# Gated linear attention: 16-wide score products of the meta tokens at each level, or one fp32 product per head with three key blocks

## What was changed

The scores among the 16 meta tokens are no longer built up through the units i = 0 to 4. Queries 14 and 15 against keys 0 to 13 are given by the decay of the keys up to token 14, which two scans per head make (`ko`); three versions of the two queries (`qv`) cover what lies before, after and between them. In unit i = 8 one pair of fp32 products with `km` (three blocks of keys: for the meta tokens, the first 128 and the second 128) and the last six columns of the meta tokens with all others gives these scores and the meta keys' rows of both tiles; the 16x128 pairs of the units 8 and 9 go. VectorE fills `qv` and `km` and adds up the versions under a mask made once on GpSimd. The pair that had 16 columns on the right in unit 8 now has 128.

```diff
@@ -238,6 +239,12 @@
         at_r = sb("at_r", [P, T], F32R, at=M + 18 * TB)
         v_r = sb("v_r", [P, D], F32R, at=zone + 48 * TB)
         vm = sb("vm", [META, 2, P], at=lmask_at + 7 * P * 2)
+
+        VERS, QV0 = 3, META - 6
+        qv = sb("qv", [P, 2 * GLA_HEADS, 2 * VERS], at=lmask_at + 7 * P * 2 + 2 * P * 4)
+        qv_mask = sb("qv_mask", [META, 2 * VERS], at=lmask_at + 7 * P * 2 + 2 * P * 4 + 16 * GLA_HEADS * VERS)
+        km = sb("km", [P, 9 * META], at=tail_at)
+        ko = sb("ko", [P, 2, 2, META], at=tail_at + 9 * META * 4)
         kc = sb("kc", [P, 2, 2, T], at=M + 14 * TB)
 
         MT = max(PARTS)
...
@@ -275,7 +282,7 @@
             pads ml_sel ml_c ml_cbk ml_ln ml_nm ml_en ml_cols ml_colc ml_cb ml_scores ml_x_done ml_w_done ml_pn ml_used
             ml_ptdone ml_ptcopied ml_pv ml_stored ml_normed ml_made po_sq po_sum po_ss po_rt po_gate
             gu_mm gu_x gu_neg gu_ln gu_min b_done gl_kc gl_km gl_up gl_g gl_cp gl_pv gl_stored
-            lmask_done out_done out_evac out_sent sel_done""".split()
+            lmask_done qv_mask_done out_done out_evac out_sent sel_done""".split()
         for n in all_sems:
             S(n)
 
...
@@ -1519,7 +1535,32 @@
 
             def gla():
                 dve.wait_ge(S("lmask_done"), 14)
+                dve.wait_ge(S("qv_mask_done"), 1)
                 dve.wait_ge(S("pads"), 5)
+                V.memset(km[:, :], 0.0)
+
+                def meta_start(hd, a, lq, lk):
+
+                    o = ko[:, hd % 2, :, :]
+                    V.tensor_copy(qv[:, 2 * hd:2 * hd + 2, 2:4], lq[:, :, Q0:META])
+                    for j in range(2):
+                        V.tensor_tensor_scan(o[:, j, 0:Q0 - 1][:, ::-1], a[0][:, j, 1:Q0][:, ::-1], ones[:, 0:Q0 - 1], 1.0,
+                                             ALU.mult, ALU.mult)
+                    link(V.tensor_copy(o[:, :, Q0 - 1:META], lk[:, :, Q0 - 1:META]))
+                    V.tensor_tensor(o[:, :, 0:Q0 - 1], o[:, :, 0:Q0 - 1], lk[:, :, 0:Q0 - 1], ALU.mult)
+
+                def meta_rows(hd, rq, lk):
+
+                    if hd:
+                        dve.wait_ge(S("gl_g"), units.index((hd - 1, NL - 1)) + 1)
+                    V.tensor_copy(rq[:, :, QV0:META], qv[:, 2 * hd:2 * hd + 2, :])
+                    V.tensor_copy(km[:, 0:2 * META].rearrange("p (j s) -> p j s", s=META), ko[:, hd % 2, :, :])
+                    V.tensor_copy(km[:, 2 * META:4 * META].rearrange("p (j s) -> p j s", s=META), lk[:, :, 0:META])
+
+                def tile_total(a):
+
+                    r = a[:, :, META + P - 1:META + P]
+                    return bass.AP(r.tensor, r.offset, [list(v) for v in r.ap[:-1]] + [[0, META]])
 
                 def step(n):
 
...
@@ -1533,19 +1574,18 @@
                         dve.wait_ge(S("b_done"), hd + 1)
                         if hd >= 2:
                             dve.wait_ge(S("gl_g"), units.index((hd - 2, NL)) + 1)
+                        meta_start(hd, a, lq, lk)
                         link(V.tensor_tensor(rq, lq, a[0], ALU.mult))
-                        V.tensor_tensor(lq, lq, a[1], ALU.mult).then_inc(S("gl_up"), 1)
+                        link(V.tensor_tensor(lq, lq, a[1], ALU.mult))
+                        V.tensor_copy(qv[:, 2 * hd:2 * hd + 2, 4:5], lq[:, :, Q0:Q0 + 1])
+                        V.tensor_copy(qv[:, 2 * hd:2 * hd + 2, 5:6], rq[:, :, Q0 + 1:META]).then_inc(S("gl_up"), 1)
                         return
                     l = i - 1
                     kind, H = LEVELS[l]
                     if i == 1:
                         dve.wait_ge(S("gl_kc"), hd + 1)
                     if kind == "edge":
-                        for x, d in ((lq, 1), (lk, 0)):
-                            r = a[d][:, :, META + P - 1:META + P]
-                            ins = V.tensor_tensor(x[:, :, 0:META], x[:, :, 0:META],
-                                                  bass.AP(r.tensor, r.offset, [list(v) for v in r.ap[:-1]] + [[0, META]]), ALU.mult)
-                        ins.then_inc(S("gl_up"), 1)
+                        V.tensor_tensor(lq[:, :, 0:META], lq[:, :, 0:META], tile_total(a[1]), ALU.mult).then_inc(S("gl_up"), 1)
                         return
                     for x, d, right in ((lq, 1, False), (lk, 0, False), (rq, 0, True), (rk, 1, True)):
                         o = half_of(x, l, right)
...
@@ -1553,8 +1593,19 @@
                     link(ins)
                     t0, t1 = level_span(l)
                     v = bc[:, :, 2 * hd:2 * hd + 2, t0:t1].rearrange("p d a (g b) -> p d a g b", b=2 * H)
-                    V.tensor_tensor(v[:, :, :, :, 2 * H - 1], v[:, :, :, :, H - 1], v[:, :, :, :, 2 * H - 1],
-                                    ALU.mult).then_inc(S("gl_up"), 1)
+                    ins = V.tensor_tensor(v[:, :, :, :, 2 * H - 1], v[:, :, :, :, H - 1], v[:, :, :, :, 2 * H - 1], ALU.mult)
+                    if H == 1:
+
+                        ins = V.tensor_copy(qv[:, 2 * hd:2 * hd + 2, 0:2], rq[:, :, Q0:META])
+                    if H == 16:
+
+                        meta_rows(hd, rq, lk)
+                    if H == P // 2:
+
+                        link(ins)
+                        ins = V.tensor_tensor(km[:, 4 * META:6 * META].rearrange("p (j s) -> p j s", s=META),
+                                              lk[:, :, 0:META], tile_total(a[0]), ALU.mult)
+                    ins.then_inc(S("gl_up"), 1)
 
                 def take(u):
 
...
@@ -1569,8 +1620,6 @@
                         if hd >= 2:
                             dve.wait_ge(S("gl_pv"), 4 * (hd - 1))
 
-                        V.scalar_tensor_tensor(at_m[0:META, s, 0:META], b[0:META, 2 * P:2 * P + META], 2.0, ident[0:META, 0:META],
-                                               ALU.mult, ALU.mult)
                         ins = V.scalar_tensor_tensor(diag, strided(b, [[P, 2], [1, P]]), 2.0, bcast(ident[:, :], 2),
                                                      ALU.mult, ALU.mult)
                         ins.then_inc(S("gl_cp"), 1)
...
@@ -1578,14 +1627,16 @@
                     kind, H = LEVELS[l]
                     if kind == "in":
                         mk = lmask[:, l, :].bitcast(U16)
-                        if H <= 8:
-                            V.copy_predicated(at_m[0:META, s, 0:META], mk[0:META, 0:META], b[0:META, 2 * P:2 * P + META])
                         ins = V.copy_predicated(diag, bcast(mk, 2), strided(b, [[P, 2], [1, P]]))
                     elif H == META:
-                        V.tensor_copy(at_m[0:META, s, META:META + P], b[0:META, 0:P])
-                        ins = V.tensor_copy(at_t[:, s, 0, 0:META], b[:, P:P + META])
+                        link(V.tensor_tensor(at_m[0:META, s, 0:2 * VERS], b[0:META, 0:2 * VERS], qv_mask[:, :], ALU.mult))
+                        V.tensor_reduce(at_m[0:META, s, Q0:META], at_m[0:META, s, 0:2 * VERS].rearrange("p (v t) -> p t v", t=2),
+                                        AX.X, ALU.add)
+                        o = 2 * VERS
+                        V.tensor_copy(at_m[0:META, s, META:META + P], b[32:32 + META, o:o + P])
+                        V.tensor_copy(at_m[0:META, s, META + P:T], b[64:64 + META, o + P:o + 2 * P])
+                        ins = V.tensor_copy(at_t[:, s, 0, Q0:META], b[:, EDGE + Q0:EDGE + META])
                     else:
-                        V.tensor_copy(at_m[0:META, s, META + P:T], b[0:META, 0:P])
                         V.tensor_copy(at_t[:, s, 0, META + P:T], b[:, P:2 * P])
                         ins = V.tensor_copy(at_t[:, s, 1, 0:META + P], b[:, 2 * P:3 * P + META])
                     ins.then_inc(S("gl_cp"), 1)
...
@@ -2002,7 +2053,6 @@
                     pe.wait_ge(S("gl_cp"), u - 1)
                 if i == 0:
                     L, R = left_of(hd, "k"), left_of(hd, "q")
-                    gram(b[0:META, 2 * P:2 * P + META], 0, META, 0, META, L, R)
                     gram(b[:, 0:P], META, P, META, P, L, R)
                     gram(b[:, P:2 * P], META + P, P, META + P, P, L, R).then_inc(S("gl_g"), 1)
                     return
...
@@ -2012,15 +2062,13 @@
                 kind, H = LEVELS[i - 1]
                 lk, lq, rk, rq = left_of(hd, "k"), left_of(hd, "q"), right_of(hd, "k"), right_of(hd, "q")
                 if kind == "in":
-                    if H <= 8:
-                        gram_woven(b[0:META, 2 * P:2 * P + META], hd, i, 0, META)
                     gram_woven(b[:, 0:P], hd, i, META, P)
                     ins = gram_woven(b[:, P:2 * P], hd, i, META + P, P)
                 elif H == META:
-                    gram(b[0:META, 0:P], 0, META, META, P, lk, rq)
-                    ins = gram(b[:, P:P + META], META, P, 0, META, rk, lq)
+                    for j in range(2):
+                        mm(b[:, 0:T - QV0], km[:, META * j:META * j + P], rq[:, j, QV0:T], start=(j == 0), stop=(j == 1))
+                    ins = gram(b[:, EDGE:EDGE + P], META, P, 0, P, rk, lq)
                 else:
```

(9 more changed lines are left out.)

## What the kernel has to compute

```python
def _gla_chunk(s_mat, inp):
    q, k, v, log_a = inp
    ...
    bcum = jnp.cumsum(log_a, axis=2)
    decay = jnp.exp(jnp.where(tri[:, :, None], bcum[:, :, :, None, :] - bcum[:, :, None, :, :], -jnp.inf))
    a = jnp.einsum('bhtd,bhsd,bhtsd->bhts', q, k, decay)
    o = jnp.einsum('bhtd,bhde->bhte', q * jnp.exp(bcum), s_mat) + jnp.einsum('bhts,bhse->bhte', a, v)
    ...
# _odd_mixer
    o = _bidirectional(_gla_chunk, init,
                       (qh, kh, vh, to_bhtd(log_gate(lr_f, 0))),
                       (qh, kh, vh, to_bhtd(log_gate(lr_b, 1))), GLA_CHUNK)
# reference
    return h[:, N_META:]
```

## Where the time went without the edit

| | before |
|---|---|
| median of 3 runs | 2323.25 us (2322.96 to 2324.06) |
| profiled execution, span | 2321.6 us |
| instructions | 50536 |
| PE busy | 2306.7 us (99%) |
| PEld busy | 2258.5 us (97%) |
| DVE busy | 1624.2 us (70%) |
| ACT busy | 1199.5 us (52%) |
| POOL busy | 90.0 us (4%) |
| chain that ended last | PE 96%, DVE 2%, ACT 1%, issue 1% |

### Its profile

How to read it: one execution, slowest core, us unless ns; L and a number is a source line. 1 busy time by engine, 2 the same in 40 slices (tenths; PEclk the granted TensorE clock), 3 DMA queues, 4 the chain that set the end, 5 groups by cost and what they waited for, 6 DMA issues and landing times.

```text
span 2321.6 us, 50536 instructions
## 1 busy us (share of the span) xinstructions
PE 2306.7 (99%) x19274; PEld 2258.5 (97%) x19274; DVE 1624.2 (70%) x2337; ACT 1199.5 (52%) x1699; POOL 90.0 (4%) x147
## 2 busy tenths in 40 slices
PE   8999999999999999999999999999999999999999
PEld 7999999999999999999999999999999999999998
DVE  6677677777746775677587767777777567766775
ACT  5567567554434444444477445455545444444543
POOL 1010012000000000000021011000000000000000
PEclk9999999999999999999999999999999999999999
DMA  6555665556565565656666544555566666666665
GB/s 199 164 163 156 170 170 158 181 176 198 185 198 180 181 202 185 194 181 195 190 180 185 152 118 129 149 189 185 187 203 197 206 190 192 193 209 192 193 203 169
DMA packets 431892, 420.36 MB, mean 181 GB/s; under 512 B 26162, under 2 KB 430940, under 8 KB 431740
## 3 DMA queue, kind: packets, MB, share of 16 engines
q1 hardware_dynamic: 418472, 415.52, 57.7%
q10 hardware_dynamic: 13284, 2.94, 1.0%
HBM read 416.31 MB, written 2.10 MB: 180 GB/s over the span
## 4 chain that ended last, share of the span: by engine, by line
PE 96%; DVE 2%; ACT 1%; issue 1%; DMA 0%; ACTq 0%; POOL 0%; DVEq 0%; POOLq 0%
PE ps L1716 30%; PE ps L1714 27%; PE ps L1715 27%; PE ps L1712 6%; PE ps L1966 1%; DVE w_lo L1155 1%; PE ps L1960 1%; PE ps L1793 1%; PE ps L1794 1%; PE ps L1751 0%; PE ps L1920 0%; PE ps L1839 0%; PE ps L1878 0%; DMA tok<-in_meta_tokens 0%; ACT w_hi L647 0%
## 5 line engine op out<-in xcount | busy, mean ns | idle before, releaser
L1714 PE MATMUL ps<-act_hi,w_hi 128*128 128x272 f32 (+1 forms) x4864 | 1360.4, 280 | 3.9 <-DVE w_lo L1155 3.8
L1716 PE MATMUL ps<-act_hi,w_lo 128*128 128x272 f32 (+1 forms) x4864 | 1349.5, 277 | 0.0
L1715 PE MATMUL ps<-act_lo,w_hi 128*128 128x272 f32 (+1 forms) x4864 | 1349.4, 277 | 0.0
L1155 DVE TENSOR_TENSOR w_lo<-raw,w_hi 128x1024 fp32r<-128x1024 f32 (+1 forms) x800 | 949.9, 1208 | 453.3 <-ACT w_hi L647 423.3
L647 ACT ACTIVATE w_hi<-raw 128x1024 fp32r<-128x1024 f32 (+1 forms) x796 | 812.7, 1034 | 631.3 <-PE ps L1716 602.5
L1714 PEld LDWEIGHTS ps<-act_hi,w_hi 128*128 128x128 f32 x4864 | 924.1, 190 | 8.0 <-DVE w_lo L1155 4.8
L1715 PEld LDWEIGHTS ps<-act_lo,w_hi 128*128 128x128 f32 x4864 | 924.1, 190 | 0.6
L1716 PEld LDWEIGHTS ps<-act_hi,w_lo 128*128 128x128 f32 x4864 | 923.9, 190 | 0.0
L1716 PE MATMUL ps<-g_both,w_lo 128*128 128x272 f32 (+1 forms) x1408 | 388.4, 276 | 0.0
L1716 PEld LDWEIGHTS ps<-g_both,w_lo 128*128 128x128 f32 x1408 | 268.2, 190 | 0.0
L1712 PE MATMUL ps<-g_both,w_hi 128*128 128x512 f32 x676 | 222.2, 383 | 0.0
(11 more groups left out here) (311 smaller groups left out, 1213.8 us busy)
## 6 DMA issues: line engine op xcount, KB each, us to landing
raw<-in_ffn_w_up SPq DMA_DIRECT2D x352, 512.0 KB, 4.6
raw<-in_ffn_w_down SPq DMA_DIRECT2D x128, 512.0 KB, 4.3
raw<-in_ab_w_in SPq DMA_DIRECT2D x96, 512.0 KB, 3.9
raw<-in_c_w_in SPq DMA_DIRECT2D x96, 512.0 KB, 3.8
raw<-in_ffn_w_down SPq DMA_DIRECT2D x64, 384.0 KB, 3.9
raw<-in_ab_w_out SPq DMA_DIRECT2D x32, 512.0 KB, 4.4
raw<-in_c_w_out SPq DMA_DIRECT2D x32, 512.0 KB, 4.4
tok<-in_x SPq DMA_DIRECT2D x8, 256.0 KB, 7.0
```

What stands on the lines that cost most here:

```text
L1155: V.tensor_tensor(w_lo[:, s % 4, 0:kc * 256], raw[:, s % 4, 0:kc * 256], w_hi[:, s % 4, 0:kc * 256].bitcast(F32), ALU.subtract).then_inc(S ...
L1714: mm(o, wh, moving(xh, kk), start=(c == 0 and k == 0), stop=False)
L1715: mm(o, wh, moving(xl, kk), start=False, stop=False)
L1716: ins = mm(o, wl, moving(xh, kk), start=False, stop=end)
```

## Forecast, written ahead of the run

TensorE was taken to bound the attention stage, busy 33.8 of 34 us. Products removed less added, 7.8 + 1.8 - 1.4 = 8.2 us, minus 1.5 us of new waiting, gave 6.7 us less: 2316.5 us, range 2313.5 to 2320.0.

## Measured

Change in run time: -0.25%.

| | before | after |
|---|---|---|
| median, the two kernels side by side, 12 runs each | 2323.02 us (2321.62 to 2324.78) | 2316.74 us (2315.88 to 2319.08) |
| ratio after / before | | 0.9975, 95% interval 0.9968 to 0.9982 |
| profiled execution, span | 2321.6 us | 2314.3 us |
| instructions | 50536 | 50382 |
| PE busy | 2306.7 us | 2295.9 us |

The change made the kernel 6.3 us faster in the medians. 96 fewer matmul records are in the page (19274 to 19178), and VectorE has 33 more instructions.

The account below looks back on a forecast made before the run.

Parts of the forecast that it names:

- The 16x16 pairs: Attention stage, five units per head: removing 20 fp32 pairs at 0.39 us each takes 7.8 us off TensorE.
- The pair of 16x128 products taken from the last level of each head: Last level, four times: removing it saves about half of an eight-record unit, 0.45 us each, 1.8 us in all.
- The level before it: Level before the last: two 262-column products and a 128x128 pair take 1.45 us, not 1.09; four times 0.35, 1.4 us.
- New waits of TensorE for VectorE: Head starts, mostly heads 2 and 3: VectorE's added short operations make TensorE wait 1.5 us more.
- about 1 us of added work stands ahead of all that: Head start: about 1 us of new VectorE work precedes taking scores, starting the head and splitting weights.
- The rival: Short operations delay four heads by over 2.5 us each, giving 10 us back: 2325 us; within 0.2% had chance 0.16.

## Review

### Why the prediction was right, and where its terms were off

The main cause of the gain is what the prediction named: TensorE sets the end of the stage in which linear attention runs beside the weight products, and the change takes products out of TensorE's queue. The kernel went from 2323.02 to 2316.74 us; 2316.5 was forecast, 2313.5 to 2320.0 the range. But that the middle was met so closely is luck: TensorE was relieved of 1.6 us more than was forecast and waited for 1.7 us more, and the two nearly cancelled.

**The 16x16 pairs, 20 x 0.39 = 7.8 us: right.** The kernel before with these pairs and their small readers left out, and nothing put in, went from 2323.24 to 2315.79 us, 7.5 us less. The stage between the first and the last piece of score products shrank from 213.74 to 206.24 us, 7.5 us, with 0.3 us more of waiting in it.

**The pair of 16x128 products taken from the last level of each head, forecast at 0.45 us: too small.** The level fell from 1.68 to 0.94 us in the chain, 0.74 us per head, 3.0 us in all instead of 1.8. The pair that went had 16 columns of weights and stood ahead of pairs with 128. The queue of weight loads at this level (start us, us, what), first in the kernel before, then in the changed one:

```profile
1346.64 0.19 PEld L1716 LDWEIGHTS ps<-act_hi,w_lo 128*128 128x128 f32 x1
1346.96 0.33 PEld L1960 LDWEIGHTS ps<-proj_all 128*16 128x16 f32 x4
1347.50 0.99 PEld L1960 LDWEIGHTS ps<-proj_all 128*128 128x128 f32 x8 [0.21 <-issue]
```

```profile
1343.12 0.19 PEld L1767 LDWEIGHTS ps<-act_hi,w_lo 128*128 128x128 f32 x1
1343.23 1.00 PEld L2011 LDWEIGHTS ps<-proj_all 128*128 128x128 f32 x8
```

The narrow pair begins 0.32 us after the load ahead of it, where a pair with 128 columns begins after 0.11 to 0.12, and the next pair begins 0.54 us after it: 0.20 + 0.54 = 0.74 us. The 16x16 pairs of the kernel before also begin 0.32 us after the load ahead, but the pause of 0.21 us behind does not follow them (unit at distance 0, head 0; the eight wide loads alone take 0.97 us in the changed kernel):

```profile
1277.64 0.19 PEld L1716 LDWEIGHTS ps<-act_hi,w_lo 128*128 128x128 f32 x1
1277.96 1.16 PEld L1960 LDWEIGHTS ps<-proj_all 128*16 128x16 f32 x12
```

So they cost 0.20 + 0.19 = 0.39 us, and half of a unit of full pairs is not the price of a narrow pair with 128 moving columns (those of the right operand, which pass the weights). Why the loads pause behind the one and not behind the other is not shown.

**The level before it, at which the new product with three key blocks comes in, forecast at 0.35 us more per head: a little too large.** It went from 1.09 to 0.88 + 0.45 = 1.33 us, 0.24 more, 1.0 us in all instead of 1.4. The price of a product of 262 columns was taken from a piece of 0.53 us for one of 258 columns, while the same product held the chain for 0.44 us at other places; the two new ones took 0.44 us each. So TensorE was left with 7.8 + 3.0 - 1.0 = 9.8 us less, where 8.2 was forecast.

**New waits of TensorE for VectorE, forecast at 1.5 us and at heads 2 and 3: the right place, but less than half of what came, and the mechanism was incomplete.** TensorE waited for 3.4 us, 1.7 at each of the two, against 0.2 before. The step that failed is "about 1 us of added work stands ahead of all that": the work's own time is not what costs. It moves the second product of the queries, which stands ahead of the release (the signal on which TensorE takes the head's next unit), into GpSimd's sum of squares, and the two engines slow each other: the product took 1.86 us beside GpSimd and 0.73 alone, the copy behind it 0.58 and 0.17. With the sums put off by three or four ticks, the turns of attention work between weight slots (to 30 and 40 instead of 26 and 37), so that they no longer meet a head's start, the changed kernel took 2313.44 us, its stage 204.82 instead of 207.12, and 0.7 us of waiting was left. Of that, 0.5 us again has a VectorE product in its chain that a sum met, 1.27 us instead of 0.19. The pair of runs on the kernel before says the same without the gain in the way: with the added operations at the heads' starts alone the stage took 216.85 us, against 213.74, and the kernel 2327.49 us, against 2323.24; with the sums moved as well it was 213.91 us, and 2322.90 against 2323.18. In the kernel before, the last product ahead of the release had already begun when GpSimd's sum came (1379.98 and 1380.44 us, head 2), and stayed at 0.72 us. The prediction looked at VectorE alone and not at this margin of half a microsecond, though a sign of it was there: the weight split right behind the start of head 3 took 2.31 us in the kernel before, where others took 1.22.

**The order of the queue was not the remedy.** With the release put ahead of all but one of the added operations, the changed kernel took 2315.77 us and its stage 206.28, a gain of 0.8 to 1 us and not the 3.4 of the two waits: the GpSimd sum then fell on the copies behind the release, and TensorE waited for 2.6 us a little later, for the merged keys and for the key blocks.

**The sum.** 9.8 - (3.4 - 0.2) = 6.6 us, and the stage shrank from 213.74 to 207.12 us, 6.6 us. The prediction had 8.2 - 1.5 = 6.7. The medians differ by 6.3 us.

**The rival, a kernel no faster for 2.5 us lost at each of four heads:** two heads lost 1.7 us each, and the other two, at whose starts GpSimd rested, lost nothing. The level that fills the key blocks made no wait in the changed kernel.

### What to carry to other kernels

When an engine bounds a stage, what small products cost is read from the chain with and without them: here a pair of 16x16 took nearly as long as a pair of 128x128, so twenty of them were worth removing. Operations added to a second engine are not costed by their own length alone: look in the timeline at what the engine that disturbs it (GpSimd for VectorE) does in the next microsecond, because a shift of half a microsecond can move a product on the path into its way. If it does, move the work that nobody waits for; reordering the disturbed queue only chose who was hit here. Then look at what the moved work meets at its new place.

### What the runs showed of the hardware

- A pair of fp32 products of 16x16 held TensorE for 0.39 us in this stream, a pair of 128x128 for 0.44 us (half of 0.89). One product of 262 columns held it for 0.44 us, as long as a pair of 128 columns.
- In the stream of weight loads the first load of an fp32 pair with 16 columns of weights came 0.32 us after the load ahead of it, and that of a pair with 128 columns 0.11 to 0.12 us after. With 128 moving columns a pause of 0.21 us followed the narrow pair as well, with 16 moving columns none; removing the pair was worth 0.74 us in the first case and 0.39 in the second.
- A VectorE copy of two fp32 elements per partition, 0.16 us alone, took 1.25 us when it started 0.05 us after a GpSimd addition of 1.27 us; a VectorE product of 544 elements went from 0.73 to 1.86 us, one of 32 elements from 0.19 to 1.27. The page "SBUF — State Buffer" of the Trainium skill, section "Who interferes with whom", calls the ports that the two engines share an exclusive lock. The numbers agree with whoever comes second waiting for about what is left of the first one's instruction, whatever its own length: 1.09 us lost by the copy, 1.13 and 1.08 by the products, beside GpSimd instructions of 1.27 to 1.29 us.
